# Attention units taken two at a time on TensorE, side work on even units, the first two softmax sums in one addition

### What is the reference?

```python
def _block_attention(q_nope, q_ropes, key_sets):
    ...
        for qr, (kn, kr, _) in zip(q_ropes, key_sets):
            qrb = lax.dynamic_slice_in_dim(qr, s0, Q_BLOCK, axis=1)
            logits.append(jnp.einsum('bqhn,bkhn->bhqk', qn, kn)
                          + jnp.einsum('bqhr,bkr->bhqk', qrb, kr))
        s = jnp.concatenate(logits, axis=-1).astype(jnp.float32) * ATTN_SCALE
        p = jax.nn.softmax(s, axis=-1).astype(v_all.dtype)
        return jnp.einsum('bhqk,bkhv->bqhv', p, v_all)
...
def _back(x, gate, a_out, attn, g_b, w_o):
    y = jnp.concatenate([a_out, attn * jax.nn.silu(g_b)], axis=-1) @ w_o
    return x + gate * y
...
        attn = _block_attention(qn, (qr_rot, qr), ((kn, kr_rot, vv), (kn_c, kr_c, v_c)))
        xs = _back(xs, gate, a_out, attn, g_b, w_o[l])
    y_sample = _rmsnorm(xs, final_g)
```

### Which lines change?

On TensorE the steps of a pair (U, U+1), U even, now come in this order: latent scores of U+2, rotary scores of U+2, rotary scores of U+3, latent scores of U+3, all side work of both units, product of U, product of U+1. Before, each unit had latent scores, rotary scores, side work, product. The waits of the scores on the exps are the same ones. Side steps stand at even units, the two halves of an output projection always together. On VectorE the copy of the first PT of 20 into accD and the addition of the second become one addition of the two.

```diff
--- before.py
+++ after.py
@@ -84,42 +84,39 @@
         u = 20 * (pb + 1)
         put(u + 2, ("rsum", pb))
         put(u + 4, ("rln", pb))
-        put(u + 5, ("vup", pb))
-        put(u + 7, ("rex", pb))
-        put(u + 9, ("vmix", pb))
+        put(u + 6, ("vup", pb))
+        put(u + 6, ("rex", pb))
+        put(u + 8, ("vmix", pb))
     for k in range(8):
         put(10 + k, ("gate", k))
         put(22 + 4 * k, ("wog", k))
 
     for ob in range(NB):
         b0 = 40 * ob
-        at = [(b0 + 13, b0 + 14), (b0 + 20, b0 + 20), (b0 + 26, b0 + 27), (b0 + 28, b0 + 29), (b0 + 34, b0 + 35),
-              (b0 + 40, b0 + 40), (b0 + 46, b0 + 47), (b0 + 48, b0 + 49)]
-        sq = [b0 + 28, b0 + 35, b0 + 48, b0 + 53]
-        if ob == 0:
-            at[0] = (20, 20)
-        if ob == NB - 1:
-            at[4:] = [(b0 + 31, b0 + 32), (b0 + 33, b0 + 34), (b0 + 35, b0 + 36), (b0 + 37, b0 + 38)]
-            sq = [b0 + 28, b0 + 32, b0 + 36, b0 + 43]
+        at = [b0 + i for i in ((20, 20, 28, 30, 32, 34, 36, 40) if ob == 0 else
+                               (10, 12, 16, 20, 28, 30, 36, 40 if ob < NB - 1 else 38))]
+        sq = [b0 + i for i in ((28, 32, 36, 50) if ob == 0 else (16, 28, 36, 50 if ob < NB - 1 else 40))]
         for i in range(8):
             for k in range(2):
-                put(at[i][k], ("op", ob, i // 2, i % 2, k))
+                put(at[i], ("op", ob, i // 2, i % 2, k))
         for j in range(4):
             put(sq[j], ("ysq", ob, j))
-            put(sq[j] + 1, ("yrs", ob, j))
-            put(sq[j] + 2, ("yfin", ob, j))
+            put(sq[j] + 2, ("yrs", ob, j))
+            put(sq[j] + 3, ("yfin", ob, j))
     return side
 
 
 def make_plan_b():
     plan = []
     side = side_plan()
-    for U in range(160):
-        plan.append(("S", U + 1))
-        plan += side.get(U, [])
-        plan.append(("unit", U))
+    for U in range(0, 160, 2):
+        plan.append(("S", U + 2))
+        for V in (U, U + 1):
+            plan += side.get(V, [])
+            plan.append(("unit", V))
         if U % 20 == 0 and U > 0:
             plan.append(("oca", U // 20 - 1))
+        plan.append(("PV", U))
     plan += [("oca", 7)]
     for U in range(160, 180):
         plan += side.get(U, [])
@@ -591,8 +588,8 @@
                               stop=True).then_inc(F_full, 1)
 
 
-            def scores(U):
-                b, pair, c = U // 40, (U // 20) % 2, U % 20
+            def scores_begin(U):
+                b = U // 40
                 if U == 0:
                     for h in range(4):
                         pe.wait_ge(*tdone(("ctk", h + 1)))
@@ -605,22 +602,37 @@
                         pe.wait_ge(F_done[i], max(v // 6 + 1 for v in TB.F.values() if v % 6 == i))
                 else:
                     pe.wait_ge(a_exp, U - 1)
-                if c == 0 and pair == 0 and b > 0:
+                if U % 40 == 0 and b > 0:
                     for h in range(4):
                         pe.wait_ge(*fdone(("q", b + 1, h)))
                     pe.wait_ge(v_qr, 2 * b + 2)
-                k0 = c * 128
+
+            def latent(U, first):
+                b, pair, k0 = U // 40, (U // 20) % 2, (U % 20) * 128
                 ps = psA[U % 2]
+                for hh in range(2):
+                    q0 = b * 2048 + (2 * pair + hh) * 512
+                    ins = pe.matmul(ps[:, hh * 512:(hh + 1) * 512], lhsT=ckvT[:, k0:k0 + 128],
+                                    rhs=QpT[:, q0:q0 + 512], start=first, stop=not first)
+                return ins
+
+            def rotary(U, first):
+                b, pair, c = U // 40, (U // 20) % 2, U % 20
+                ps, k0, r0 = psA[U % 2], c * 128, b * 1024 + pair * 512
                 Qr = QrR if c < 16 else QrU
                 for hh in range(2):
-                    q0 = b * 2048 + (2 * pair + hh) * 512
-                    pe.matmul(ps[:, hh * 512:(hh + 1) * 512], lhsT=ckvT[:, k0:k0 + 128], rhs=QpT[:, q0:q0 + 512],
-                              start=True, stop=False)
-                r0 = b * 1024 + pair * 512
-                for hh in range(2):
                     ins = pe.matmul(ps[:, hh * 512:(hh + 1) * 512], lhsT=KrT[hh * 64:hh * 64 + 64, k0:k0 + 128],
-                                    rhs=Qr[hh * 64:hh * 64 + 64, r0:r0 + 512], start=False, stop=True)
-                ins.then_inc(S_full, 1)
+                                    rhs=Qr[hh * 64:hh * 64 + 64, r0:r0 + 512], start=first, stop=not first)
+                return ins
+
+            def scores(U):
+
+                scores_begin(U)
+                latent(U, True)
+                rotary(U, False).then_inc(S_full, 1)
+                scores_begin(U + 1)
+                rotary(U + 1, True)
+                latent(U + 1, False).then_inc(S_full, 1)
 
             scores(0)
             for step in PLAN_B:
@@ -628,19 +640,20 @@
                 if kind == "S":
                     if step[1] < 160:
                         scores(step[1])
-                elif kind == "unit":
-                    U = step[1]
-                    c = U % 20
-                    pe.wait_ge(a_exp, U + 1)
-                    if U == 0:
-                        for i in (4, 5):
-                            pe.wait_ge(F_done[i], max(v // 6 + 1 for v in TB.F.values() if v % 6 == i))
-                    elif c == 0:
-                        pe.wait_ge(a_oc, U // 20)
-                    for hh in range(2):
-                        ins = pe.matmul(psO[:, hh * 512:(hh + 1) * 512], lhsT=ckv_tok[:, c * 128:(c + 1) * 128],
-                                        rhs=PT[U % 4][:, hh * 512:(hh + 1) * 512], start=(c == 0), stop=(c == 19))
-                    ins.then_inc(e_pv, 1)
+                elif kind == "PV":
+                    for U in (step[1], step[1] + 1):
+                        c = U % 20
+                        pe.wait_ge(a_exp, U + 1)
+                        if U == 0:
+                            for i in (4, 5):
+                                pe.wait_ge(F_done[i], max(v // 6 + 1 for v in TB.F.values() if v % 6 == i))
+                        elif c == 0:
+                            pe.wait_ge(a_oc, U // 20)
+                        for hh in range(2):
+                            ins = pe.matmul(psO[:, hh * 512:(hh + 1) * 512], lhsT=ckv_tok[:, c * 128:(c + 1) * 128],
+                                            rhs=PT[U % 4][:, hh * 512:(hh + 1) * 512], start=(c == 0),
+                                            stop=(c == 19))
+                        ins.then_inc(e_pv, 1)
                 elif kind == "gate":
                     i = step[1]
                     j, n, k = i // 4, (i // 2) % 2, i % 2
@@ -1205,13 +1218,15 @@
                                 out=scb[:, j * 1024:(j + 1) * 1024].rearrange("p (k c) -> p k c", c=128),
                                 in_=src[:, j].broadcast_to([128, 8, 128]))
                         ins.then_inc(v_scb, 1)
-                    dve.wait_ge(a_exp, U + 1)
                     ad = accD[pb % 2]
-                    if c == 0:
+                    if c > 0:
+                        dve.wait_ge(a_exp, U + 1)
+                    if c == 1:
                         if pb >= 2:
                             dve.wait_ge(M_full, mfull(("rsum", pb - 2, 1)))
-                        dve.tensor_copy(out=ad[:, :], in_=PT[U % 4][:, :]).then_inc(v_acc, 1)
-                    else:
+                        dve.tensor_tensor(out=ad[:, :], in0=PT[(U - 1) % 4][:, :], in1=PT[U % 4][:, :],
+                                          op=ALU.add).then_inc(v_acc, 2)
+                    elif c > 1:
                         dve.wait_ge(v_acc, U)
                         dve.tensor_tensor(out=ad[:, :], in0=ad[:, :], in1=PT[U % 4][:, :],
                                           op=ALU.add).then_inc(v_acc, 1)
```

### What did one profiled run look like?

The page is one execution under the profiler, slowest core; times in us unless marked ns, Lnnn a source line. Parts: engine busy times, 40 slices in busy tenths (PEclk is TensorE's granted clock), DMA queues, the critical chain, the costliest instruction groups (busy, mean ns, idle before and its releaser), DMA issues.

```text
span 647.6 us, 9761 instructions; the slowest of 8 cores (638.0 to 647.6 us)
## 1 busy us (share of the span) xinstructions
PE 557.5 (86%) x2780; PEld 227.4 (35%) x2780; DVE 427.8 (66%) x584; ACT 379.4 (59%) x590; POOL 73.5 (11%) x71
## 2 busy tenths in 40 slices
PE   0136969989999999998999988999999999999674
PEld 0122424434444445443233333233333333333221
DVE  2232466295475475365868999989888897979543
ACT  3114586775574774463646676676776777776412
POOL 1435300340140320500000000000000000000000
PEclk9999889799999999999899999999999999999768
DMA  8999933060130100046930241201111020201313
GB/s 232 331 309 308 296 105 131 1 155 1 17 131 1 18 0 2 2 63 105 204 117 32 95 166 67 99 33 66 66 65 66 6 97 30 99 32 68 129 66 130
DMA packets 19906, 63.76 MB, mean 98 GB/s; under 512 B 4496, under 2 KB 5392, under 8 KB 17808
## 3 DMA queue, kind: packets, MB, share of 16 engines
q1 hardware_dynamic: 15120, 57.11, 26.0%
q0 software_dynamic: 4736, 6.03, 6.6%
HBM read 58.29 MB, written 10.88 MB: 107 GB/s over the span
## 4 chain that ended last, share of the span: by engine, by line
PE 60%; DVE 11%; DMA 10%; issue 8%; ACT 5%; SPq 2%; POOL 2%; DVEq 0%; ACTq 0%; POOLq 0%
PE p_M L692 10%; PE p_O L641 9%; PE p_A L428 8%; PE p_A L617 8%; PE p_A L621 6%; DMA s_xin<-xs 5%; PE p_O L428 4%; DVE s_accD L1216 4%; DMA s_sgb<-w_ada 3%; PE p_M L665 2%; PE p_A L437 2%; POOL s_sga L1296 2%; SPq L1365 1%; ACT s_PT L879 1%; PE p_O L437 1%
## 5 line engine op out<-in xcount | busy, mean ns | idle before, releaser
L879 ACT ACTIVATE s_PT<-p_A 128x1024 bf16<-128x1024 f32 x160 | 163.6, 1023 | 89.0 <-PE p_A L621 63.7
L1216 DVE TENSOR_TENSOR s_accD<-s_accD,s_PT 128x1024 f32<-128x1024 f32 x152 | 185.8, 1222 | 19.7 <-ACT s_PT L879 10.2
L641 PE MATMUL p_O<-s_PT,s_ckv_tok 128*128 128x512 bf16 x320 | 96.2, 382 | 6.8 <-ACT s_PT L879 4.5
L617 PE MATMUL p_A<-s_QpT,s_ckvT 128*128 128x512 bf16 x320 | 96.3, 383 | 1.4 <-DVE s_aout L1176 1.2
L621 PE MATMUL p_A<-s_QrR,s_KrT 64*128 64x512 bf16 x256 | 50.4, 390 | 0.0
L1018 DVE TENSOR_REDUCE s_ss<-s_sga 128x4 f32<-128x512 f32 x20 | 13.6, 684 | 49.8 <-POOL s_sga L1296 49.8
L617 PEld LDWEIGHTS p_A<-s_QpT,s_ckvT 128*128 128x128 bf16 x320 | 31.0, 98 | 40.6 <-issue 4.3
L692 PE MATMUL p_M<-s_w_gate,s_aout 128*128 128x512 bf16 x128 | 35.6, 404 | 7.8 <-DVE s_sgb L1229 4.0
L641 PEld LDWEIGHTS p_O<-s_PT,s_ckv_tok 128*128 128x128 bf16 x320 | 25.0, 97 | 48.6 <-issue 32.6
L1261 DVE TENSOR_TENSOR s_yres<-p_M,s_xres 128x512 f32<-128x512 f32 x32 | 22.0, 689 | 24.8 <-PE p_M L692 17.9
L1296 POOL TENSOR_TENSOR s_sga<-s_vt 128x512 f32<-128x512 f32 x20 | 22.6, 1131 | 115.7 <-ACT s_vt L772 115.7
(11 more groups left out here) (243 smaller groups left out, 836.9 us busy)
## 6 DMA issues: line engine op xcount, KB each, us to landing
s_xres<-xs SPq DMA_DIRECT2D x16, 512.0 KB, 3.8
ys<-s_yres SPq DMA_DIRECT2D x16, 512.0 KB, 2.9
s_xin<-xs SPq DMA_DIRECT2D x8, 512.0 KB, 4.7
s_wo_st<-w_o SPq DMA_DIRECT2D x8, 512.0 KB, 3.8
s_xin<-xp SPq DMA_DIRECT2D x4, 512.0 KB, 9.0
s_QpT<-w_ada SPq DMA_DIRECT2D x2, 1024.0 KB, 11.7
s_aout<-w_ada SPq DMA_DIRECT2D x2, 1024.0 KB, 16.1
s_sgb<-w_ada SPq DMA_DIRECT2D x2, 1024.0 KB, 21.2
```

Of the source, the lines that this page charges most:

```text
L617: pe.matmul(ps[:, hh * 512:(hh + 1) * 512], lhsT=ckvT[:, k0:k0 + 128], rhs=QpT[:, q0:q0 + 512], start=True, stop=False)
L641: ins = pe.matmul(psO[:, hh * 512:(hh + 1) * 512], lhsT=ckv_tok[:, c * 128:(c + 1) * 128], rhs=PT[U % 4][:, hh * 512:(hh + 1) * 512], star ...
L879: act.activation(out=PT[U % 4][:, :], in_=psA[U % 2][:, :], func=AF.Exp).then_inc(a_exp, 1)
L1216: dve.tensor_tensor(out=ad[:, :], in0=ad[:, :], in1=PT[U % 4][:, :], op=ALU.add).then_inc(v_acc, 1)
```

### What were the times without the change?

| what | before |
|---|---|
| time, median of 3 runs (lowest, highest) | 647.69 us (647.38, 648.33) |
| profiled execution: its time, its span on the slowest core | 649.25 us, 647.6 us |
| PE busy | 557.5 us (86%) |
| VectorE (DVE) busy | 427.8 us (66%) |
| ScalarE (ACT) busy | 379.4 us (59%) |
| exp, L879, x160 | 163.6 us, 1023 ns each |
| addition into accD, L1216, x152 | 185.8 us, 1222 ns each |
| PT product, L641, x320 | 96.2 us |
| latent scores, L617, x320 | 96.3 us |
| rotary scores, L621, x256 | 50.4 us |

### Faster or slower?

Change in run time: +3.7%.

| | before | after |
|---|---|---|
| time, median | 648.01 us (4 runs) | 672.47 us (4 runs, three of them 671.58 to 672.56) |
| ratio to before, 95% interval | 1 | 1.0372 (1.0351 to 1.0392) |
| span of the slowest core in the profiled execution | 647.6 us | 670.9 us |
| PE busy | 557.5 us | 547.0 us |
| VectorE busy | 427.8 us | 422.8 us |

The kernel became slower by 3.7%, about 24 us, with less busy time on all three engines. (The trace of the changed kernel's slowest core lacks 49 of its 2780 matmul records; its cores with a whole record show 546.5 to 550.6 us of PE, those of the kernel before 551.8 to 557.5.) So nothing was added; the engines wait more. In some executions of most kernels a die, or a pair of cores, ran at a lower granted clock throughout: the ratios leave these out, and no trace is read on such a core.

A forecast was written before the change was run, and what follows sets the result against it. The prediction took TensorE as the nearest limit in phase B, with VectorE close behind. From 16 us saved on TensorE it took 5 us off, leaving 11 us: 647.7 - 11 = about 637 us, range 630 to 646 us.

The forecast's parts named there:

- What bounds the kernel: Phase B: TensorE is the nearest limit, 84.3 and 87.4 of 90 us busy, VectorE close behind at 82.2 and 76.0.
- The gain on TensorE: Score matmuls: 80 fewer trips into the 64-row matmuls and out, 0.2 us each, 16 us of TensorE's time.
- The addition on VectorE: First two PT of each 20: VectorE loses eight casts of 0.69 us, 5.5 us.
- I take 5 us off for that: Deduction from 16 us: VectorE soon sets the pace and sometimes waits for output projections behind both units' scores.
- The strongest way to the other side: VectorE held up about 1 us at each of 28 whole-projection evictions; ends near 653 us; slower by over 0.2%: chance 0.08.

### Why was the prediction wrong?

It said: faster, 637 us (630 to 646). It was 672.47 us, 3.7% slower.

**The cause in a sentence.** Side results on TensorE (row sums, value up-projections, output projections) come two exps later in the new order, while ScalarE and VectorE still ask for them at the old distance or nearer; so TensorE waited 38.2 us for exps in the sample's attention, where it had waited 4.5 us, and that outweighed a gain of about the size predicted.

**What bounds the kernel: right for before, not for after.** TensorE was the nearest limit, 84 and 87 of 90 us busy. After the change it is 70 and 80 of 90, with no other engine fuller than before. I priced the change as work taken off the busiest engine and did not ask whether that engine could still be fed.

**The gain on TensorE: right in kind and about right in size.** I took 0.2 us for each trip into the 64-row matmuls and out, 80 trips, 16 us. Where units carry gate matmuls and TensorE waits for nothing, a pair went from 4.31 to 4.10 us, 0.21 us for the trip; in stretches with no side work it went from 2.72 to 2.47 us, part of which was a wait for the exp. With ScalarE and VectorE taking side results two units later, and TensorE's order untouched, the kernel took 632.25 us in a single execution, beside 645.32 and 648.78 us of the kernel before: about 15 us under it. From the first exp to the last TensorE was busy 272.3 us there and 286.4 before, 14 us less, some 2 of them because one projection stands outside that stretch, and idle 15.1 and 11.4 us. So the difference is not one of fewer waits. The Trainium skill's page "TensorEngine Tiling (Array Packing)", section "Key Properties", says that a change of tiling mode drains the TensorE. The traces agree: in the kernel before, 0.53 us lay between starts from latent to rotary scores and 0.43 us from product to latent scores, for the same 1024 columns.

**The addition on VectorE: right.** I counted 5.5 us off VectorE for the eight copies of 0.69 us; they went, and VectorE is busy 5.0 us less. That part alone was not tried; the kernel with the later consumers keeps it, so it is not what made the kernel slower.

**The step that failed: "I take 5 us off for that".** I named part of the mechanism, projections behind both units' scores and VectorE held up by them, and took 5 us off the 16 for it, without working it out. It is the main cause, and with what I left out of it (ScalarE's steps) it measured about 40 us, not 5: 672.47 us with ScalarE and VectorE at their places, 632.25 us with only their steps that need side results, and the squares, roots and multiplies behind these, set two units later. Counted in TensorE's waits for exps the loss is 34 us (38.2 less 4.5). In the order by pairs side work of unit U (U even) stands behind scores that need the exp of U+1, where it had stood behind scores that need the exp of U-1. Every side result comes two exps later. ScalarE and VectorE work strictly through their own lists, so a logarithm, an eviction or a square that is asked for at the old distance stops the exps and additions behind it, and these feed TensorE: a ring, in which all three wait in turn. From the first exp to the last TensorE waited 38.2 us for exps, and with the later places 9.2. The exps' own wait for additions, 43.2 us from 440 to 630 us, went too with the later places, but moving the logarithm alone brought 11 us and left it at 42.9, so it is a sign and no measure.

**What I did not look at: the distances in the lists.** The diff shortened several of them. Two of the prompts' squares stood six and eight units behind their last projections and then stood two behind, and ScalarE waited 6.2 and 9.2 us at two squares. Units 28 to 60 took 22 us longer, of which some 5 us are projections that the new places moved there. With the new places in the old order by single units the kernel took 651.9 us (+0.9%), with the old places in the order by pairs 656.5 us (+1.5%), with both 672.5 us (+3.7%). The logarithm of the row sums kept its two units, and moving this one step by two more units brought 11 us (661.2 us). I thought of VectorE's evictions alone, not of ScalarE's steps.

**The strongest way to the other side** was the right one, priced too low: 28 evictions of 1 us each, less the 16 us, would be 12 us and so 660 us, and I took part of it, 653 us. (The lists hold 32 projections among the units, of which 24 had stood in two halves; 28 is neither.) It left out the row sums, the value up-projections and the squares, and it did not count that each long pause costs again. After a pause of 4.7 us TensorE ran at a granted clock of 0.51 for 6.1 us, after one of 4.4 us at 0.57 for 4.0 us.

Still open: the order by pairs with the old places loses mainly behind unit 60 (161.5 us for 153.2 in units 60 to 144); its waits for row sums, 36.3 us for 11.6, point to the same cause, but no run moved them there. And a share of units 28 to 60 stays lost even with the later consumers (75.2 us for 61.7 before, some 5 us of it moved work). There the first projection of the next block stands at the unit at which the last weights are scaled, and TensorE waited 4.1 us for them once, in the trace with the later consumers, and 5.2 us with the new places in the order by single units. That place was not moved alone. Nor were the later consumers tried in the order by single units; from the first exp to the last TensorE stood idle 11.4 us there, which bounds what they could bring.

### What carries over to other kernels?

When a change moves one engine's work ahead of or behind its dependencies, restate for each side step how many steps of the main loop lie between its producer and its consumer on the other engine, and shift the consumers by as much as the producer's result is delayed. Busy time says what an engine may save; whether it saves it is decided by the in-order lists of the engines that feed it. A reordering that makes a kernel slower while every engine's busy time falls is not yet refuted: look for what the busiest engine waits for, follow it through the other engines' lists to the step that stands too early, and move that step. When two kernels are compared stretch by stretch, count first whether the stretches hold the same work.

### What did the runs show of the hardware?

- Going from 128-row matmuls to 64-row ones cost 0.10 us: for 1024 columns 0.53 us between starts at the change, 0.43 us without one. The way back cost as much: from two 64-row matmuls of 512 columns, side by side, to the next 128-row one were 0.33 us, where 512 columns take 0.22 us. With two changes for each pair of units in place of four, a pair with eight gate matmuls took 4.10 us for 4.31.
- A pause of 4.7 us on TensorE was followed by 6.1 us at a granted clock of 0.51, though matmuls then ran without a break; 0.59 us for a pair of 512-column matmuls became 1.01 to 1.03 us. After that it was 1.00 again. After another pause, of 4.4 us, 4.0 us went by at 0.57.
- An f32 sum of two bf16 tiles took VectorE 1216 ns, the sum of an f32 and a bf16 tile 1222 ns, for 128 x 1024 elements each: two bf16 inputs were no faster. The bf16 to f32 copy took 685 ns.
